# Layer norms normalised partly on ScalarE, the embedding projection inside the seam of its norm, and one more small buffer

**Trace summary.** One profiled execution on the slowest core, in us unless ns is written; L12 is line 12 of the kernel. 1 busy time (PEld: TensorE's weight loads), 2 busy tenths in 40 slices (PEclk: granted clock), 3 DMA queues, 4 the chain that ended last, 5 costly groups with the idle time before them and its releaser, 6 DMA issues. The chain is left out here.

```text
span 3289.4 us, 45155 instructions
## 1 busy us (share of the span) xinstructions
PE 3076.6 (94%) x19506; PEld 2506.5 (76%) x19506; DVE 1615.6 (49%) x1841; ACT 554.3 (17%) x829; POOL 2102.4 (64%) x941
## 2 busy tenths in 40 slices
PE   8999999889889999999899999998899899999996
PEld 6888777667768778888688887767677678788875
DVE  5331323776646674221883215238766476733127
ACT  1000025333310010000110000453333100100000
POOL 7887675322228778887788877743221488788774
PEclk9999999989999999999999999999899999999998
DMA  4333331111013333322223323311110133333231
GB/s 136 97 97 96 99 111 54 49 43 31 28 34 96 116 96 103 96 96 94 92 90 96 98 95 109 95 48 45 43 35 28 46 90 122 99 100 96 96 103 64
DMA packets 202289, 268.26 MB, mean 82 GB/s; under 512 B 12376, under 2 KB 130476, under 8 KB 201964
## 3 DMA queue, kind: packets, MB, share of 16 engines
q1 hardware_dynamic: 193920, 242.59, 24.3%
q10 hardware_dynamic: 8172, 22.79, 2.0%
HBM read 259.04 MB, written 6.29 MB: 81 GB/s over the span
## 5 line engine op out<-in xcount | busy, mean ns | idle before, releaser
L1069 POOL TENSOR_TENSOR w_hi<-w_raw,zero 128x1024 fp32r<-128x1024 f32 (+2 forms) x468 | 944.6, 2018 | 1111.8 <-PE ps L818 1101.6
L1072 POOL TENSOR_TENSOR w_lo<-w_raw,w_hi 128x1024 fp32r<-128x1024 f32 (+2 forms) x468 | 1159.8, 2478 | 36.7
L818 PE MATMUL ps<-hT_hi,w_hi 128*128 128x512 f32 x2288 | 918.8, 402 | 18.4 <-DVE hT_lo L1491 12.5
L818 PE MATMUL ps<-hT_lo,w_hi 128*128 128x512 f32 x2288 | 898.0, 392 | 0.0
L818 PE MATMUL ps<-hT_hi,w_lo 128*128 128x512 f32 x2288 | 897.1, 392 | 0.0
L818 PEld LDWEIGHTS ps<-hT_hi,w_hi 128*128 128x128 f32 x2288 | 432.4, 189 | 122.4 <-issue 18.7
L818 PEld LDWEIGHTS ps<-hT_hi,w_lo 128*128 128x128 f32 x2288 | 432.3, 189 | 93.2
L818 PEld LDWEIGHTS ps<-hT_lo,w_hi 128*128 128x128 f32 x2288 | 432.8, 189 | 88.9 <-issue 2.9
L1534 DVE TENSOR_TENSOR act_raw<-silu,ps 128x512 f32<-128x512 f32 x88 | 59.9, 681 | 549.6 <-PE ps L818 549.6
L818 PE MATMUL ps<-w_hi,aT_hi 128*128 128x512 f32 x704 | 278.4, 396 | 0.0
L818 PE MATMUL ps<-w_hi,aT_lo 128*128 128x512 f32 x704 | 278.1, 395 | 0.0
(11 more groups left out here) (298 smaller groups left out, 3689.4 us busy)
## 6 DMA issues: line engine op xcount, KB each, us to landing
w_raw<-in_w_in SPq DMA_DIRECT2D x104, 512.0 KB, 3.6
w_raw<-in_ffn_wg SPq DMA_DIRECT2D x176, 256.0 KB, 2.8
w_raw<-in_ffn_wu SPq DMA_DIRECT2D x176, 256.0 KB, 3.1
w_raw<-in_ffn_wd SPq DMA_DIRECT2D x88, 512.0 KB, 3.6
w_raw<-in_w_in SPq DMA_DIRECT2D x96, 128.0 KB, 2.3
w_raw<-in_w_out SPq DMA_DIRECT2D x16, 512.0 KB, 3.7
w_raw<-in_ple_gate SPq DMA_DIRECT2D x16, 512.0 KB, 3.6
ln_rows<-in_ln_g ACTq DMA_DIRECT2D x8, 512.0 KB, 3.9
```

The costliest lines, as they stand in the source:

```text
L818: ins = nc.tensor.matmul(o, l_, r_, start=first, stop=last)
L1069: nc.gpsimd.tensor_tensor(w_split[0][:, q, :, 0:w], w_raw[:, r, :, 0:w], zero[:, 0:1].unsqueeze(2).to_broadcast([P, 2, w]), ALU.add).then_ ...
L1072: nc.gpsimd.tensor_tensor(w_split[1][:, q, :, 0:w], w_raw[:, r, :, 0:w], w_split[0][:, q, :, 0:w].bitcast(F32), ALU.subtract).then_inc(*st ...
```

**Timings so far.**

| what | value |
|---|---|
| median of 3 runs | 3291.22 us (3290.09 to 3291.44) |
| profiled execution | 3291.27 us, span 3289.4 us |
| TensorE busy (matmul) | 3076.6 us, 94% |
| GpSimd busy | 2102.4 us, 64% |
| VectorE busy | 1615.6 us, 49% |
| ScalarE busy | 554.3 us, 17% |
| granted TensorE clock, mean | 0.971 |

**Task.**

```python
DEPTH, SEQ, D_MODEL, D_FF, PLE_DIM = 2, 512, 1024, 2816, 256
for i in range(DEPTH):
    h = layer_norm(ALPHA * h + 0.5 * swiglu(h, ffn1_wg[i], ffn1_wu[i], ffn1_wd[i]), ln_g[i, 0], ln_b[i, 0])
    mix = hybrid_mixer(h, ...)            # RWKV-7, stick-breaking attention, HGRN2, gated and merged
    h = layer_norm(ALPHA * h + mix, ln_g[i, 1], ln_b[i, 1])
    h = layer_norm(ALPHA * h + 0.5 * swiglu(h, ffn2_wg[i], ffn2_wu[i], ffn2_wd[i]), ln_g[i, 2], ln_b[i, 2])
    ple = jax.nn.sigmoid(h @ ple_gate[i]) * (p[i] @ ple_proj[i])
    h = layer_norm(ALPHA * h + ple, ln_g[i, 3], ln_b[i, 3])
```

**Change tried.** The normalisation (x - mean) * rstd becomes x * rstd + shift, with shift = -mean * rstd made by VectorE in a new 4-element-per-partition buffer. ScalarE applies it in two passes of 512 columns per token tile; of the last tile VectorE does the upper 512 columns itself. The transposes wait for the halves apart, and the lower half of the last tile goes ahead of its upper half. For q = 2, the embedding projection (`pproj`) runs between the transposes of tiles 0 to 2 and those of the last tile; ScalarE copies its eight results from PSUM to `ple_in`. The embedding gate (`pgate`) becomes the last product of a layer, with `tail=3` in its second half. The new buffer `ln_shift` stands ahead of the activation buffers and so moves their addresses. Several semaphores of VectorE's own steps are merged into one (`rw_made`).

```diff
         for half in range(2):
+            add(("pproj", L, half), [(a["ple_proj"][L], 512 * half, 0, 512)], PLE, four)
+        for half in range(2):
             add(("pgate", L, half), [(a["ple_gate"][L], 512 * half, 0, 512)], D, four)
-            add(("pproj", L, half), [(a["ple_proj"][L], 512 * half, 0, 512)], PLE, four)
...
         ln_rstd = sb(ctx, "ln_rstd", [P, NT, 1])
+        ln_shift = sb(ctx, "ln_shift", [P, NT, 1])
...
+                ple_in = sb(o2, "ple_in", [P, 2, 4, 512])
...
-            def to_feature_major(L, q):
+            def to_feature_major(L, q, beside=None):
                 b = {}
+                low, high = range(0, 4), range(4, 8)
                 if q < 0:
-                    parts = [(range(0, 4), range(NT)), (range(4, 8), range(NT))]
+                    parts = [(low, range(NT)), (high, range(NT))]
+                elif beside is not None:
+                    parts = [(low, range(NT - 1)), None, (low, [NT - 1]), (high, range(NT))]
                 else:
-                    parts = [(range(0, 4), range(NT - 1)), (range(4, 8), range(NT - 1)), (range(8), [NT - 1])]
-                for ks, ts in parts:
+                    parts = [(low, range(NT - 1)), (high, range(NT - 1)), (low, [NT - 1]), (high, [NT - 1])]
+                for part in parts:
+                    if part is None:
+                        beside()
+                        continue
+                    ks, ts = part
...
-                        if q >= 0 and ks[0] == 0:
-                            pe.wait_ge(*after("xn_ready", L, q, t))
+                        if q >= 0:
+                            pe.wait_ge(*after("xn_low" if ks is low else "xn_high" if t < NT - 1 else "xn_last", L, q, t))
...
-                to_feature_major(L, 2)
-                for k in range(2):
-                    pe.wait_ge(*after("pT_rest", L, k))
+                def embedding():
+                    for k in range(2):
+                        pe.wait_ge(*after("pT_rest", L, k))
+                    held = [banks_of[("hT", L, 2, k)] for k in range(4)]
+                    for half in range(2):
+                        run(dense(("pproj", L, half), pT, False, lambda m: ("ple_in", L, half, m),
+                                  among=[x for x in every if x not in held]))
+                    for k in range(4):
+                        used_last(("hT", L, 2, k))
+                to_feature_major(L, 2, beside=embedding)
                 for half in range(2):
                     run(dense(("pgate", L, half), hT, False, lambda m: ("ple_sig", L, half, m),
-                              own_x=stream_split(L, 2) if half == 0 else None))
-                    run(dense(("pproj", L, half), pT, False, lambda m: ("ple_mul", L, half, m), tail=1))
+                              own_x=stream_split(L, 2) if half == 0 else None, tail=3 * half))
...
                 for t in range(NT):
                     now("ln_var", L, q, t)
                     nc.scalar.activation(ln_rstd[:, t, :], ln_mv[:, t, 1:2], ACT.Sqrt, bias=ln_eps[:, :]).then_inc(*step("ln_sqrt", L, q, t))
+                    now("ln_shift", L, q, t)
+                    ends = [("xn_low", 0, 512)] + ([("xn_high", 512, D)] if t < NT - 1 else [])
+                    for name, lo, hi in ends:
+                        nc.scalar.activation(h_tok[:, t, lo:hi], h_tok[:, t, lo:hi], ACT.Identity, bias=ln_shift[:, t, :],
+                                             scale=ln_rstd[:, t, :]).then_inc(*step(name, L, q, t))
+                if q == 2:
+                    for half in range(2):
+                        for m in range(4):
+                            now("dense_done", "pproj", L, half, m)
+                            nc.scalar.activation(ple_in[:, half, m, :], ps[banks_of.get(("pproj", L, half, m), 0)][:, :],
+                                                 ACT.Copy).then_inc(*step("ple_in", L, half, m))
...
                 chain(v.reciprocal(ln_rstd[:, t, :], ln_rstd[:, t, :]))
-                v.tensor_scalar(h_tok[:, t, :], h_tok[:, t, :], ln_mv[:, t, 0:1], ln_rstd[:, t, :], ALU.subtract, ALU.mult).then_inc(
-                    *step("xn_ready", L, q, t))
+                v.scalar_tensor_tensor(ln_shift[:, t, :], ln_mv[:, t, 0:1], -1.0, ln_rstd[:, t, :], ALU.mult, ALU.mult).then_inc(
+                    *step("ln_shift", L, q, t))
+                if t == NT - 1:
+                    v.tensor_scalar(h_tok[:, t, 512:D], h_tok[:, t, 512:D], ln_mv[:, t, 0:1], ln_rstd[:, t, :], ALU.subtract,
+                                    ALU.mult).then_inc(*step("xn_last", L, q, t))
...
-                        now("dense_done", "pproj", L, half, m)
-                        b = ps[banks_of.get(("pproj", L, half, m), 0)]
+                        now("ple_in", L, half, m)
-                        v.tensor_tensor(ple_pr[:, :], ple_sig[:, m, :], b[:, :], ALU.mult).then_inc(*step("ple_mul", L, half, m))
+                        v.tensor_tensor(ple_pr[:, :], ple_sig[:, m, :], ple_in[:, half, m, :], ALU.mult).then_inc(*step("ple_mul", L, half, m))
```

More of the change, by code:

```diff
@@ L558, in prepare_dve @@
                 mu = parT[:, R_MU + 4 * m + ft:R_MU + 4 * m + ft + 1]
-                v.tensor_tensor(rw_d[:, :], u[:, 0:SEQ], u[:, 1:SEQ + 1], ALU.subtract).then_inc(*step("rkv_dif", L, ft, m))
+                v.tensor_tensor(rw_d[:, :], u[:, 0:SEQ], u[:, 1:SEQ + 1], ALU.subtract).then_inc(*step("rw_made", L, ft, "dif", m))
                 yield
-                now("rkv_dif", L, ft, m)
+                now("rw_made", L, ft, "dif", m)
                 v.scalar_tensor_tensor(rkv[:, m, :], rw_d[:, :], mu, u[:, 1:SEQ + 1], ALU.mult, ALU.add).then_inc(
@@ L570, in prepare_dve @@
             now("rw_sw", L, ft)
-            v.tensor_tensor_scan(rw_cs[:, :], starts[:, :], rw_sw[:, :], 0.0, ALU.mult, ALU.add).then_inc(*step("rw_cs", L, ft))
+            v.tensor_tensor_scan(rw_cs[:, :], starts[:, :], rw_sw[:, :], 0.0, ALU.mult, ALU.add).then_inc(*step("rw_made", L, ft, "cs"))
             yield
-            now("rw_cs", L, ft)
+            now("rw_made", L, ft, "cs")
             v.tensor_tensor(rw_e3[:, :], rw_cs[:, :], rw_sw[:, :], ALU.subtract).then_inc(*step("rw_csm", L, ft))
@@ L581, in prepare_dve @@
             v.tensor_scalar(rw_k2[:, :], rw_a[:, :], 1.0, parT[:, R_KA + ft:R_KA + ft + 1], ALU.subtract, ALU.mult).then_inc(
-                *step("rw_ka", L, ft))
+                *step("rw_made", L, ft, "ka"))
             yield
-            now("rw_ka", L, ft)
+            now("rw_made", L, ft, "ka")
             v.scalar_tensor_tensor(rw_k2[:, :], rw_k2[:, :], 1.0, rkv[:, 1, :], ALU.add, ALU.mult).then_inc(*step("rw_k2", L, ft))
@@ L600, in prepare_dve @@
             yield
-            v.tensor_tensor(k_inv[:, :], rw_k2[:, :], rw_cs[:, :], ALU.mult).then_inc(*step("rw_ki", L, ft))
+            v.tensor_tensor(k_inv[:, :], rw_k2[:, :], rw_cs[:, :], ALU.mult).then_inc(*step("rw_made", L, ft, "ki"))
             yield
-            now("rw_ki", L, ft)
+            now("rw_made", L, ft, "ki")
             chunk = lambda x: x[:, :].rearrange("p (c n) -> p c n", n=HEAD)
@@ L610, in prepare_dve @@
             v.scalar_tensor_tensor(rw_kk[:, :], rw_kk[:, :], SS_SCALE ** 0.5, rw_ss[:, :], ALU.mult, ALU.mult).then_inc(
-                *step("rw_kkn", L, ft))
+                *step("rw_made", L, ft, "kkn"))
             yield
-            now("rw_kkn", L, ft)
-            v.tensor_tensor(rw_b[:, :], rw_kk[:, :], rw_a[:, :], ALU.mult).then_inc(*step("rw_b_", L, ft))
+            now("rw_made", L, ft, "kkn")
+            v.tensor_tensor(rw_b[:, :], rw_kk[:, :], rw_a[:, :], ALU.mult).then_inc(*step("rw_made", L, ft, "b"))
             yield
@@ L617, in prepare_dve @@
             yield
-            now("rw_b_", L, ft)
-            v.tensor_tensor(b_inv[:, :], rw_b[:, :], rw_cs[:, :], ALU.mult).then_inc(*step("rw_bi", L, ft))
+            now("rw_made", L, ft, "b")
+            v.tensor_tensor(b_inv[:, :], rw_b[:, :], rw_cs[:, :], ALU.mult).then_inc(*step("rw_made", L, ft, "bi"))
             yield
-            now("rw_bi", L, ft)
+            now("rw_made", L, ft, "bi")
             v.tensor_tensor(chunk(rw_bd), chunk(b_inv), last, ALU.mult).then_inc(*step("rw_kd", L, ft))
@@ L1512, in norm @@
                     for t in range(NT):
-                        now("xn_ready", L, q, t)
+                        now("xn_low", L, q, t)
+                        now("xn_high" if t < NT - 1 else "xn_last", L, q, t)
                         if t >= 2:
```

**Forecast.** TensorE was taken to bound the kernel except in the seams, where it waits for VectorE's norm chain. Terms 11.6 + 10 + 3 + 2 = about 26 us gave 3265 us, likeliest range 3250 to 3278.

**After the run.** New time over old: 0.9985, so close to no change.

The change takes 3285.45 us, median of 20 runs (3281.08 to 3290.60); the kernel before takes 3289.95 us in 20 runs (3288.24 to 3291.44). The ratio is 0.9985, 95% interval 0.9979 to 0.9992: 4.5 us faster, where about 26 us had been forecast. The runs of the change spread over 9.5 us, three times as wide as before, and go with the mean granted clock (0.972 in the fastest, 0.969 in the slowest). The profiled execution is the slowest, 3290.60 us, span 3288.8 us; so its trace shows where time moved, and not the size of the gain.

A forecast was written before the change was run, and what follows sets the result against it.

The forecast's parts named there:

- The moved addresses I count as nothing: Activation buffers moved by the new buffer: no gain or loss in the sum; a slowing of mixer passes only in the slower-kernel case.
- about 2.9 us a seam, 11.6 us in all: Four seams of norms 0 and 1: earlier fourth tile and a 0.6 to 0.8 us ScalarE half pass replacing 2.50 us.
- about 5 us each: Two seams of norm 2: projection matmuls fill 5.3 us of TensorE idle time and vanish behind the gate; 10 us.
- `tail=3` ... about 1.5 us for the last split: End of the embedding gate: the tail holds the whole ring of weights, so TensorE waits about 1.5 us.
- Norm 3, four normalisations one after another behind the last matmul: After the gate: serial normalisations spend the 5 us gained ahead to within about 1 us a layer; 2 us gained.
- Perhaps 1.5 us each: Behind norm 2's two seams: granted clock of 0.76 for 10 us recovers with TensorE kept busy; 3 us.
- the 21.6 us promised for it and the filled seam of norm 2 together: The 11.6 us forecast for the seams of norms 0 and 1 and the 10 us for those of norm 2.

**Why the prediction was wrong.**

Main cause: two effects that the prediction had left out or made small nearly cancel. The moved addresses give 17.8 us: the kernel before, with nothing but an unused 16-byte buffer ahead of its activation buffers, took 3272.13 us against 3289.89. The rest of the change, with the addresses left as they were, costs 13.5 us: 3302.50 us against 3288.98. The forecast was 3265 us, with nothing from the addresses and about 26 us gained by the rest, and the measured time is 3285.45 us. That the change came out faster at all, as forecast, is luck: the gain is the addresses'.

1. **"The moved addresses I count as nothing": wrong, the largest gain of the change.** Matmuls with an operand in a moved buffer started 233.3 ns apart and now start about 227 ns apart, like those whose operands did not move; a down product fell from 123.05 to 119.57 us. The buffers had begun 32 bytes past a multiple of 64 and now begin on one. It did not matter whether the operand was the stationary one (`aT`, the activations of the down products) or the moving one (`yT`, those of the mixer's branches). The trace of before already held it: the start-to-start distances of its matmuls fall into two kinds, by the buffer of the operand, and I had not looked.

2. **Norms 0 and 1, "about 2.9 us a seam, 11.6 us in all": the term was mis-sized.** The four seams gave 4.0 us. The half pass on ScalarE was as short as thought (0.81 us), and `h_raw` was ready early; but the half pass left to VectorE still took 2.19 us, and the first cast behind it, 0.42 us when alone, took 2.53 us. In the kernel before the same two places took 2.49 and 1.26 us: what the first gave up the second took, and more. Beside GpSimd's passes, which start behind TensorE's last matmuls, both ended about 0.3 us after the GpSimd pass that ran then. With those splits cut to 8 columns the half pass took 0.54 us, the cast 0.43 us, each of the four seams 2.7 us less, and the kernel 3255.29 us. I had seen the 2.50 us pass before the change and taken it for a cost that goes with the pass; it was mostly a wait that passes on to the next fast instruction. The Trainium skill, SBUF — State Buffer, section "Who interferes with whom", says that a VectorE instruction in a two-port mode and GpSimd take the shared ports for a whole instruction each, and that the one that comes second is fully blocked. The trace agrees on the blocking, 2.53 us against 0.42; that the later one waits it does not confirm for the half pass, which is recorded 0.02 us ahead of GpSimd's and was still drawn out.

3. **Norm 2, "about 5 us each": 2.9 us once the tail is set aside.** With one tail slot in place of three, the stretch from the last down matmul to the last of projection and gate took 63.7 us against 66.6. The idle time was filled (TensorE busy 15.68 of 19 us in the seam), but at its end the `hT_lo` pass took 2.72 us, where it takes 0.69 with GpSimd's splits cut.

4. **"`tail=3` ... about 1.5 us for the last split": the step that turned the sign.** With `tail=3` the last three weight slots are walked one output tile after the other, so all three are wanted within about 3 us. It cost 11.0 us: with one such slot and all else as changed the kernel took 3274.46 us. The waits are 1.67 and 3.93 us in the second layer, and each layer has such a pair. In a seam a split takes GpSimd 1.9 + 2.4 us; in the gate VectorE is applying gain and bias to `h_tok`, and a slot takes 2.87 + 3.26 us, so GpSimd was behind before the tail began.

5. **Norm 3, four normalisations one after another behind the last matmul: larger than what was gained ahead, and not as new as the prediction had it.** From the last matmul it took 21.08 us to the next block (18.06 before), and 30.78 us to the end (28.49). The prediction had them run "beside the projection" before the change. In the last norm only the first square root did, 1.3 us ahead of the last matmul; the other three already stood behind it. In the change the first root starts 2.3 us behind the last matmul, and the tiles then follow in 3.0 us in place of 3.7, which gives back about half of that. In the first layer GpSimd's splits add to it: with them cut, norm 3 took 15.99 us in place of 21.08. With the projection put back behind the gate, and without the long tail, the kernel took 3265.38 us, 20.1 us less than the change: 11.0 us of that are the tail, and the other 9 lie mostly in norm 3, since with one tail slot it took 25.15 us against 15.37 with the projection put back. How much of it ScalarE's order costs by itself stays open: moving each root behind its own sigmoid took 3291.69 us, as every switch between the two functions loads a table in 1.28 us.

6. **The sum counts the gain at norm 2 twice.** The term for norm 3 says that the 5 us gained ahead in each layer are spent there, all but 1 us; yet both the 10 us gained and the 2 us left over stand in the sum. By its own terms it should have been 16.6 us in place of 26.6, about 3275 us, still 10 us under the measured time. From the last down product to the next block, or to the end, the change measured 7.9 us longer in the first layer and 7.2 us longer in the second, where the prediction had each about 1 us shorter.

7. **"Perhaps 1.5 us each" from the clock behind norm 2: outweighed.** Behind that seam the granted clock was 0.83 over 10 us where it had been 0.76, which is worth 0.7 us a layer; but the waits in the gate brought new drops of 1.8 us each. Those behind the seams of norms 0 and 1 cost 2.6 to 2.9 us each, against 1.6 to 2.7 before (the profiled execution of the change is its slowest).

Left over as sound: ScalarE's normalisation, with the new order of the transposes, is worth 6.7 us (3265.38 against 3272.13 us with the buffer alone), about a third of the 21.6 us promised for it and the filled seam of norm 2 together. In the traces of the two, 4.5 us of it lie in the four seams of norms 0 and 1, which had been promised 11.6, and 2.7 us in norm 3 of the first layer.

**What to carry to other kernels.**

Before pricing a change, ask where every buffer will stand after it: compare the start-to-start distance of like matmuls whose operands lie in different buffers, and if one kind is slower, look first at where its buffers begin, here 32 bytes past a multiple of 64. A VectorE pass that is several times as long as its like may be a wait, as it was here on GpSimd: look at what GpSimd does beside it, since removing that pass can hand the wait to the next one. Here the seams became shorter when GpSimd's splits were left out of them; moving the splits elsewhere was not tried. A tail over several weight slots is only as quick as the producer of the slots in that very stretch, so time the producer there and not where it is fastest.

**What the runs showed of the hardware.**

- fp32r matmuls of 512 columns, back to back with a new stationary operand each, started 233.3 ns apart when one operand began 32 bytes past a multiple of 64 and 226.7 to 227.1 ns apart when both began on one: 3% of TensorE's time in these products, for stationary and moving operands alike. The two positions differ modulo 128 too, and these runs do not tell which multiple counts.
- A VectorE cast or scalar pass of 512 fp32 columns took 0.42 to 0.54 us alone and 2.19 to 2.53 us beside GpSimd's tensor-tensor passes in the first seam, ending 0.3 us after GpSimd's.
- The granted clock fell to the 1.2 GHz level for 5 us behind a seam in which TensorE had been busy 2.30 of 6 us, and stayed at 2.4 GHz behind one in which it had been busy 3.96 of 6 us (three of the four shortened seams had next to no drop, the fourth one of 1.6 us); behind the four longer seams a drop cost 2.6 to 2.9 us.
- A table load of ScalarE took 1.28 us, and the next function began 0.02 us behind it. The Trainium skill, ScalarE: Activation LUTs, section "What ACT_TABLE_LOAD costs", gives 1283 ns for the load, and the trace agrees; of the further 1380 ns that it adds for a drain, this trace shows none: the pass before ended at 3252.92, the load ran from 3252.94 to 3254.22, and the sigmoid began at 3254.24.
